# One decoder step on eight cores: the four prompt programs change cores

## The diff under test

The tuple that names the program of each pair of cores has another order. The roles 0, 1, 2, 3 are the programs for 272, 240, 176 and 112 positions. Before, cores 0, 2, 4, 6 ran 272, 112, 240, 176 positions; now they run 112, 176, 240, 272. The sample programs, with their sequences, stay on their cores, and the join of the outputs follows the tuple.

```diff
-PROMPT_CORES = (0, 3, 1, 2)
+PROMPT_CORES = (3, 2, 1, 0)
```

## What the kernel has to compute

```python
def reference(...):
    xp = concat([meta_tokens, x_prompt])            # 272 positions of 2048
    xs = x_sample                                   # 8 sequences of 4 positions
    xp, cp, sp = mamba_layer(xp, conv0, ssm0, *w, segs_p)
    xs, cs, ss = mamba_layer(xs, state_conv[i], state_ssm[i], *w, segs_s)
    kv_p = mla_kv_side(xp, kv_norm, w_kv_a, kv_a_norm, cos_p, sin_p)
    kv_s = mla_kv_side(xs, kv_norm, w_kv_a, kv_a_norm, cos_s, sin_s)
    qp, gp = mla_query(xp, ...)
    xp = mla_out(xp, mla_prompt_attention(qp, kv_p, r_p, w_uk, w_uv), gp, b_w_out[j])
    qs, gs = mla_query(xs, ...)
    xs = mla_out(xs, mla_sample_attention(qs, kv_s, r_s, r_past, cache_kv, page_table, w_uk, w_uv), gs, b_w_out[j])
    return (xp[:, 16:], xs, ssm_p, conv_p, kv_p, ssm_s, conv_s, kv_s)
```

## Baseline

| | |
|---|---|
| time, median of 3 | 1000.45 us (992.95 to 1013.38) |
| profiled execution | 1000.45 us, span 998.8 us, slowest core 0 |
| core 0 (272 positions) PE / DVE / ACT / POOL busy | 935.4 / 541.1 / 515.7 / 584.0 us |
| bytes moved by core 0 | 192.26 MB, mean 193 GB/s |
| core 2 (112 positions) | 932.7 us |
| core 6 (176 positions) | 917.0 us |
| cores 3 and 7 (samples) | 772.6 and 773.3 us |

### Its profile

One profiled execution on the slowest core, in us unless ns is written; L12 is line 12 of the kernel. 1 busy time (PEld: TensorE's weight loads), 2 busy tenths in 40 slices (PEclk: granted clock), 3 DMA queues, 4 the chain that ended last, 5 costly groups with the idle time before them and its releaser, 6 DMA issues. The chain is left out here.

```text
span 998.8 us, 17950 instructions; the slowest of 8 cores (771.2 to 998.8 us)
## 1 busy us (share of the span) xinstructions
PE 935.4 (94%) x7373; PEld 846.4 (85%) x7373; DVE 541.1 (54%) x854; ACT 515.7 (52%) x900; POOL 584.0 (58%) x242
## 2 busy tenths in 40 slices
PE   5999999999999999999999999999988779997884
PEld 5999999999999999989998999999976779772541
DVE  6782295358626861776187528653877682341110
ACT  7546656555655574555465555555674553332210
POOL 0568775877587667776776687667844557520000
PEclk9999999999999999999999999999999889998697
DMA  8265854555455645454566565544453464799861
GB/s 296 90 194 165 294 173 151 173 180 190 139 179 164 177 140 205 150 185 138 181 187 151 167 185 158 173 155 171 184 160 106 152 247 151 277 415 412 364 274 48
DMA packets 36886, 192.26 MB, mean 193 GB/s; under 512 B 6256, under 2 KB 7728, under 8 KB 16064
## 3 DMA queue, kind: packets, MB, share of 16 engines
q1 hardware_dynamic: 36800, 191.08, 56.4%
HBM read 187.93 MB, written 3.13 MB: 191 GB/s over the span
## 5 line engine op out<-in xcount | busy, mean ns | idle before, releaser
L571 POOL TENSOR_TENSOR pa_w_lo<-pa_raw,pa_w_hi 128x1024 fp32r<-128x1024 f32 x214 | 525.3, 2477 | 254.2 <-ACT pa_w_hi L711 226.4
L117 PE MATMUL bank<-pa_h_hi,pa_w_hi 128*128 128x272 f32 x1360 | 401.2, 295 | 13.7 <-DVE pa_w_lo L305 11.3
L119 PE MATMUL bank<-pa_h_hi,pa_w_lo 128*128 128x272 f32 x1360 | 396.0, 291 | 0.0
L118 PE MATMUL bank<-pa_h_lo,pa_w_hi 128*128 128x272 f32 x1360 | 393.8, 290 | 0.0
L711 ACT ACTIVATE pa_w_hi<-pa_raw 128x1024 fp32r<-128x1024 f32 x214 | 214.5, 1050 | 222.2 <-PE bank L119 181.5
L117 PEld LDWEIGHTS bank<-pa_h_hi,pa_w_hi 128*128 128x128 f32 x1360 | 258.6, 190 | 15.4 <-DVE pa_w_lo L305 11.3
L118 PEld LDWEIGHTS bank<-pa_h_lo,pa_w_hi 128*128 128x128 f32 x1360 | 259.0, 190 | 0.3
L119 PEld LDWEIGHTS bank<-pa_h_hi,pa_w_lo 128*128 128x128 f32 x1360 | 258.4, 190 | 0.0
L886 DVE SCALAR_TENSOR_TENSOR pa_cacc<-pa_cbuf,pa_conv_w,pa_cacc 128x272 f32<-128x272 f32 x144 | 158.1, 1098 | 18.1 <-ACT pa_cacc L720 14.7
L117 PE MATMUL bank<-pa_y_hi,pa_w_hi 128*128 128x272 f32 x448 | 133.4, 298 | 4.9 <-DVE pa_x L879 4.9
L119 PE MATMUL bank<-pa_y_hi,pa_w_lo 128*128 128x272 f32 x448 | 130.7, 292 | 0.0
(11 more groups left out here) (234 smaller groups left out, 997.6 us busy)
## 6 DMA issues: line engine op xcount, KB each, us to landing
pa_raw<-in_a_units SPq DMA_DIRECT2D x111, 1024.0 KB, 5.7
ta_slab<-in_b_w_in SPq DMA_DIRECT2D x20, 1024.0 KB, 23.3
ta_slab<-in_b_w_out SPq DMA_DIRECT2D x16, 1024.0 KB, 26.9
pa_cumb<-cum_rows_a SPq DMA_DIRECT2D x30, 272.0 KB, 6.4
ta_slab<-in_q_units SPq DMA_DIRECT2D x6, 1024.0 KB, 7.3
pa_raw<-in_kva_units SPq DMA_DIRECT2D x5, 1024.0 KB, 4.8
pa_raw<-in_uk_units SPq DMA_DIRECT2D x4, 1024.0 KB, 5.2
ta_w_uv<-in_w_uv SPq DMA_DIRECT2D x4, 1024.0 KB, 14.0
```

The source lines that it names most:

```text
L117: nc.tensor.matmul(out, a[0], b[0], start=start, stop=False)
L118: nc.tensor.matmul(out, a[0], b[1], start=False, stop=False)
L119: return nc.tensor.matmul(out, a[1], b[0], start=False, stop=stop)
L571: nc.gpsimd.tensor_tensor(w_lo[u % 2][:, c], raw[u % 2][:, c], w_hi[u % 2][:, c].bitcast(F32), ALU.subtract).then_inc(lo_done[n], 1)
```

## On the chip

| | before | after |
|---|---|---|
| median, first set of runs | 1000.49 us (992.95 to 1013.38) | 1046.53 us (1009.21 to 1052.08) |
| median, later set of runs | 976.84 us (974.78 to 981.95) | 1018.51 us (1012.00 to 1032.68) |
| span of the core with the 272-position program, profiled in the first set | 998.8 us (core 0) | 1040.3 us (core 6) |

A forecast was written before the change was run, and what follows sets the result against it. The 272-position program sets the end, bound by TensorE through the Mamba layer and by full DMA engines near the end. 1000 us plus 0 compute, plus 0 to 2 memory, less about 2: 998 us, range 989 to 1008.

The forecast's parts named there:

- TensorE's share of the work: Compute term of the 272-position program, TensorE-bound through the Mamba layer: private to a core, so 0 us.
- the memory term: Late weight stream of the 272-position program: a clash with the 240-position program on its die adds 0 to 2 us.
- The rule that a core's place is worth 0.6%: Same sample program takes 771.2 us on core 1, 775.9 us on core 5, so position itself seems worth little.
- The rival that I named: Two longest prompt programs on one die lower its clock by 3% through TensorE-bound 850 us: about 1025 us; slower-by-over-2% chance 0.07.
- The level that I took for the floor: Core 0 before, 880 to 940 us: DMA engines full at share 1.01 and 1.02, weight slabs at 412 to 414 GB/s.
- The 2 us taken off: Deduction of about 2 us from the sum: the before median of three (992.95, 1000.45, 1013.38) probably leans high.

## Afterwards

### Why the prediction was wrong

The prediction was 998 us with a range of 989 to 1008 and "within 2%" at 0.89; the changed kernel took 1046.53 us. The main cause is this: on die 1, once its sample cores have ended (near 775 us), one of the 16 DMA engines that feed a prompt core is slow. From about 840 us on its part of each weight slab lands more and more behind the other fifteen, by up to 39.3 us, and the 272-position program is the only one whose end then hangs on a saturated weight stream. With its die's two sample cores kept from ending by further ScalarE copies up to 1047 us and more, at the same placement, its core took a median of 975.2 us; with the other die's two kept from ending, by the same code, 1012.6 us; in the changed kernel of the same set 1016.3 us; on core 0 before, 973.1 to 980.3 us.

- The forecast that TensorE's share of the work would move by 0 us held. From 200 to 300 us both profiles show 783 matmuls and a granted clock of 1.00. Of the loss of 41.5 us between the two profiles all but 0.4 us lies behind 854 us.
- The step that failed is the memory term, put at 0 to 2 us; waits for slabs and for `w_uv` alone grew by 31.8 us. I looked only for programs at work that could take bandwidth, and found 417 GB/s beside a busy neighbour. But the loss needs no busy neighbour: from 940 to 960 us, on each core's own count, every other core had ended, and core 6 moved 184 GB/s at a DMA share of 0.57. Here the rate falls together with the share, because one engine is behind and the others idle: fifteen increments of a 1 MB load come together and the sixteenth late. With the 112-position program as neighbour on the die instead of the 240-position one, the long program still took a median of 1003.6 us, against some 975 us on die 0. With the 240-position program beside it on die 0 the kernel took 978.22 against 976.84 us.
- The rule that a core's place is worth 0.6%, read from the sample cores, failed too. Those cores end near 775 us, before an engine of a prompt core falls behind, so they could not show it. The prompt cores of the profile before could: at 840 to 880 us one engine of core 6 was 24.2 us behind and one of core 4 15.0 us, against 3.9 us on core 0. I had not looked at single loads there.
- The rival that I named, a lower granted clock on die 1 through the 850 us that TensorE bounds, did not happen: on core 6 it was 1.00 in every stretch from 0 to 750 us. It did fall later, to 0.50 from 940 to 960 us while TensorE waited for slabs, and TensorE's busy time grew by 5.7 us in all.
- The level that I took for the floor, a saturated stream at 412 to 414 GB/s on core 0 before, was itself disturbed in the first set: one engine was up to 21 us behind, and slabs landed a median 22.7 us after issue. In the later set, with both long programs on die 0, it was 420 GB/s and 14.5 us, and the core took 973.3 us. Whether this is all of the 2.4% between the two sets was not tried.
- The 2 us taken off because the median of three before might lean high were not there: twelve runs gave 1000.49 us against 1000.45. Without them the sum is 1000 to 1002 us; with them it was 998 to 1000, of which I took the lower end.

The Trainium skill's "HBM Reference", section "Specifications (TRN2)", says that the two cores of a pair share one memory domain, and that a core which streams alone gets about 425 GB/s. The run with cores 5 and 7 kept from ending agrees with its 420 GB/s. A shared domain does not explain the loss: with the pair's other core ended the long program streamed at 184 to 267 GB/s from 900 to 960 us, and with it held, moving 0 GB/s from 880 to 960 us as well, at 420 from 880 to 920 us.

What stays open is what an ended core does that slows an engine of its die. The runs show on which die the loss is and that it goes away if that die's sample cores do not end. When it begins is known less well, from two cores that differ: with the sample cores ended at 19 us the 240-position core had an engine 14.1 us behind at 115 us, the 272-position core of the same die only from 870 us on. The trace counts each core's time from its own first instruction and does not show that the cores start together, so distances in time between cores rest on the assumption that they do; the comparison of the two held kernels does not. The hold was done with ScalarE copies only; another way to keep a core from ending was not tried. Why die 1 suffers more than die 0 was not found.

### What to carry to other kernels

When programs of different length share a chip, the last one runs among ended cores, and its place can be worth 4%: try the longest program on each die before tuning it. Where a weight stream bounds the tail, look at how far the last of a load's increments trails the others; in this kernel a DMA share well under 1 with loads outstanding was one engine behind the others, and here a lighter neighbour on the same die did not take the loss away (1003.6 us). More buffers were not tried. A position is only judged by a program that is saturated at the same time as the one to be moved.

### What the runs showed of the hardware

- Ended cores are not neutral. With sample cores that ended at 19 us, a 240-position program on core 4 took 980.5 us instead of 931.3 us (the profiled runs of one chip), and ScalarE waited 163.3 us for weights instead of 23.9 us: leaving out half of the chip's work made another core slower.
- The disturbance hits one of a core's 16 DMA engines at a time, as far as the increments tell. In the slab loads of the changed kernel fifteen increments came within 2.5 us of each other, the sixteenth up to 39.3 us later.
- The same kernel took a median of 1000.49 us in one set of runs (992.95 to 1013.38) and 976.84 us in another (974.78 to 981.95), with no overlap.
- A core that has ended shows 0 GB/s in its own trace, and so does a held one (core 7 from 880 to 960 us), yet only the first goes with a slow engine on its die's prompt cores: 1012.6 us with the sample cores of die 1 ended, 975.2 us with them held.
